# Sparse attention, one core: the next pair's gate product in step 4 and its rotation in step 6, on every engine

## The chip, the cores and the metric

The kernel runs on one core of a Trainium2 chip, in float32 throughout. The metric is the device time of one execution in microseconds (us); a lower time is better. The times of the kernel before are those of three executions. Engines are named as in the profile: PE is TensorE (PEld its weight loads), DVE is VectorE, ACT is ScalarE, POOL is GpSimd, SP is the engine that issues the weight transfers.

## What is computed

The program is a stack of transformer layers on 512 tokens of width 1024. The layer that matters here is the third mixer, a sparse attention with 16 query heads in 4 key/value groups. Cut to what matters:

```python
def nsa_mixer(h, positions, w_in, cmp_pos, w_cmp_k1, w_cmp_k2, w_cmp_v1, w_cmp_v2, w_out):
    q, k_cmp, v_cmp, k_slc, v_slc, k_win, v_win, g_branch, gate = jnp.split(h @ w_in, splits, axis=-1)
    q = rope(q.reshape(B, S, NSA_HEADS, d), positions).reshape(B, S, KV, G, d)
    ...
    o_c, o_s = lax.map(one_block, (q_blocks, starts))     # compressed and selected branches
    ...
    o_w = banded_attention(q, rope(k_win.reshape(kv_shape), positions), v_win.reshape(kv_shape),
                           NSA_WINDOW, NSA_BLOCK_Q)
    g = jax.nn.sigmoid(g_branch.astype(jnp.float32)).reshape(B, S, KV, G, 3).astype(h.dtype)
    o = g[..., 0:1] * o_c + g[..., 1:2] * o_s + g[..., 2:3] * o_w
    return (o.reshape(B, S, NSA_WIDTH) * jax.nn.silu(gate)) @ w_out
```

Each pair of heads needs two products of the hidden state `h` with weights before its attention can be finished: its query, which is then rotated by position (rope), and its gate, which multiplies the pair's output.

## The kernel before, in words

The 16 heads are worked as 8 pairs. A pair has 17 units (`nsa_units`, line 214): unit 0 is the compressed branch of both heads; units 1 to 8 are the selected branch and units 9 to 16 the window branch, in each the query blocks j = 0 to 3 of 128 rows, first for one head, then for the other. The scores of such a unit are (j+1)*128 columns wide, so units 3 and 4 have 256 columns, units 5 and 6 have 384, and units 7 and 8 have 512. All 136 units run through one software pipeline, `attend`, of which each engine has its own copy, and in which each step starts one unit:

- PE (line 804): what is inserted at this step, then the scores of unit `step` (line 1142; 1138 for the compressed branch), the product with the values for unit `step`-3 (line 1160, both heads at once, at every second unit), and the four or fewer transpositions of the probabilities of unit `step`-2 (line 840), for which it waits until DVE has normalised that unit.
- DVE (line 2117): `maxima` adds the mask and takes the row maxima of unit `step` (line 2140), and `normalise` divides unit `step`-1 by its sum (lines 2338 and 2339). In a step that has an insert the order is normalise, insert, maxima; in another it is maxima, normalise.
- ACT (line 1540): insert, copy of the transposed probabilities of unit `step`-2 (line 1566), exponential of unit `step` (line 1555).

No scheduler reorders anything: each engine's queue holds its instructions in the order in which this code is written, and the engines meet at semaphores. The inserts are a table by step number, the same on all three engines. For pair p, with base = 17p, it holds at base+2 the query product of pair p+1, at base+4 its rotation (`turn`), at base+6 its gate product, at base+9 a product for values or keys, and for every second pair at base+11 the rotation of the keys. Pair 6 has nothing at base+9, pair 7 nothing at all.

What each insert is:

- `query`: PE multiplies h (8 blocks of 128) with the query weights, 16 matmul instructions of 512 columns (line 709). DVE takes the result out as `raw` and as `raw` times the cosine (lines 2081, 2082).
- `turn`: PE waits until the query's tile is free, and multiplies `raw` with a constant 128x128 matrix (line 709, `psum<-raw,cst`, 2 matmul instructions). DVE multiplies the result with the sine, waits for that, adds it to the cosine part and waits for that too (lines 2090, 2092). ACT has nothing here.
- `gate`: PE multiplies h with the gate weights, 16 matmul instructions again (line 709). ACT takes a tanh of it (line 1538), and DVE combines tanh and product (line 2114).

The products alternate between two PSUM banks, and the scores use three. The gate of pair p+1 goes into the buffer that pair p-1 used for its output, which DVE writes in step base+3 (line 2194).

Of the kernel before, what the change touches and what calls it, by code (L numbers as in the profile page):

```python
# [236 lines left out]
def build(nc, A, out, tables, const):  # L237

    ctx = ExitStack()
    with ctx:  # L240
# [432 lines left out]
        def _(pe):  # L673
# [333 lines left out]
            def query_tiles(raw_tiles, slots_of):  # L1007

                def query(pair):
                    slots_of[pair] = open_slot(2)  # L1010
                    raw_tiles[pair] = product(w8(slots_of[pair], 0), h_lat, KT, first_of_slot=True)

                def gate(pair):
                    product(w8(slots_of[pair], P), h_lat, KT)

                def turn(pair):
                    evacuated(raw_tiles[pair])
                    rotated(raw[:, 0, :])
                return query, gate, turn
# [43 lines left out]
            def nsa():  # L1063
# [29 lines left out]
                query, gate, turn = query_tiles({}, {})  # L1093

                def key_tile(kv):
                    keys[kv] = product(w8(open_slot(2), 0), h_lat, KT, first_of_slot=True)

                def key_turn(kv):
                    evacuated(keys[kv])
                    rotated(raw[:, 0, :])  # L1100

                def value_tile(kv):
                    value_tiles[kv] = tokens_tile(open_slot(2), P, range(TT), True)
# [61 lines left out]
                inserts = {}  # L1165
                for pair in range(7):
                    kv = pair // 2 + 1
                    base = 17 * pair
                    inserts[base + 2] = [lambda pair=pair: query(pair + 1)]
                    inserts[base + 4] = [lambda pair=pair: turn(pair + 1)]  # L1170
                    inserts[base + 6] = [lambda pair=pair: gate(pair + 1)]
                    if pair < 6 and pair % 2 == 0:
                        inserts[base + 9] = [lambda kv=kv: value_tile(kv)]
                    if pair < 6 and pair % 2:
                        inserts[base + 9] = [lambda kv=kv: key_tile(kv)]
                        inserts[base + 11] = [lambda kv=kv: key_turn(kv)]
# [305 lines left out]
        def _(act):  # L1482
            n = Counts(NAMES + ["tile"])

            def next_tile():
                tile = Tile(n.of["tile"])
                tile.at = TB[tile.bank]
                return tile
# [5 lines left out]
            def done(tile):  # L1494
                act.wait_ge(S["tile_done"], tile.done)
# [193 lines left out]
            def nsa():  # L1689
                for i in range(2):  # L1690
                    for c in range(2):
                        puts = []
                        for odd in range(2):
                            half = slice(64 * odd, 64 * odd + 64)
                            puts += [(nsa_x[i][0:64, 2 * c + odd, :], lambda bank, half=half: bank[half, :]),
                                     (nsa_x[i][64:P, 2 * c + odd, 0:T - 1], lambda bank, half=half: bank[half, 1:T])]
                        copy_tile(*puts)
                tile = next_tile()
                done(tile)
                nc.scalar.activation(nsa_g.rearrange("p j g -> p (j g)"), tile.at[:, 0:TT * 48], ACT.Exp, scale=-1.0  # L1700
                                     ).then_inc(tile_used[tile.bank], 1)
                act.wait_ge(S["zeros_ready"], n.take("zeros_ready"))
                for i in range(2):
                    bias = copy_tile((nsa_bias[:, i:i + 1], lambda bank: bank[:, 0:1]))
                    tile = next_tile()
                    done(tile)
                    evacuated(bias)
                    hidden = tile.at[:, 0:P].rearrange("p (k n) -> p k n", n=32)[:, :, 0:NSA_NC]
                    if i == 0:
                        s = nc.scalar.activation(nsa_hid[:, :, 0:NSA_NC], hidden, ACT.Silu, bias=nsa_bias[:, 0:1])  # L1710
                    else:
                        for r in range(4):
                            s = nc.scalar.activation(nsa_hid_v[:, :, r, 0:NSA_NC], hidden, ACT.Silu, bias=nsa_bias[:, 1:2])
                    s.then_inc(tile_used[tile.bank], 1)
                skip(1)
                copy_tile((nsa_kc[0:64, :, 0:32], lambda bank: bank[0:64, 0:P].rearrange("p (k n) -> p k n", n=32)),
                          (nsa_kc[64:P, :, 32:64], lambda bank: bank[64:P, 0:P].rearrange("p (k n) -> p k n", n=32)))
                copy_tile(*[(nsa_vc[r // 2][32 * r:32 * r + 32, :, 64 * (r % 2):64 * (r % 2) + 64],
                             lambda bank, r=r: bank[32 * r:32 * r + 32, 0:256].rearrange("p (k d) -> p k d", d=64))
                            for r in range(4)])  # L1720

                def key_tile(kv):
                    skip(1)

                def key_turn(kv):
                    skip(1)
                    act.wait_ge(S["rope_ready"], n.of["rope_ready"].up(1))
                    k = nsa_k[kv % 2]
                    nc.scalar.activation(k[0][64:P, 1, :], k[0][0:64, 0, :], ACT.Copy)
                    nc.scalar.activation(k[1][0:64, 0, :], k[1][64:P, 1, :], ACT.Copy  # L1730
                                         ).then_inc(S["spread_ready"], n.give("spread_ready"))

                def value_tile(kv):
                    tile = next_tile()
                    done(tile)
                    for b in range(2):
                        v = nc.scalar.activation(nsa_v[kv % 2][b],
                                                 tile.at.rearrange("p (j d) -> p j d", d=P)[:, :, 64 * b:64 * b + 64], ACT.Copy)
                    v.then_inc(tile_used[tile.bank], 1)

                def query(pair):
                    skip(1)

                def gate(pair):
                    gate_tanh(nsa_sig[:, pair % 2, :])

                def turn(pair):
                    skip(1)
                    n.of["rope_ready"].up(1)

                key_turn(0)
                value_tile(0)
                query(0)
                gate(0)
                turn(0)
                inserts = {}
                for pair in range(7):
                    kv = pair // 2 + 1
                    base = 17 * pair
                    inserts[base + 2] = [lambda pair=pair: query(pair + 1)]  # L1760
                    inserts[base + 4] = [lambda pair=pair: turn(pair + 1)]
                    inserts[base + 6] = [lambda pair=pair: gate(pair + 1)]
                    if pair < 6 and pair % 2 == 0:
                        inserts[base + 9] = [lambda kv=kv: value_tile(kv)]
                    if pair < 6 and pair % 2:
                        inserts[base + 9] = [lambda kv=kv: key_tile(kv)]
                        inserts[base + 11] = [lambda kv=kv: key_turn(kv)]
                inserts[17 * 2] = [lambda: skip(1)]
                attend(nsa_units(), -1.0, inserts=inserts)
# [212 lines left out]
        def _(dve):  # L1982
# [312 lines left out]
            def nsa():  # L2295
# [33 lines left out]
                def gate(pair):  # L2329
                    gate_tile(nsa_gate[:, pair % 2, :], nsa_sig[:, pair % 2, :], next_tile())  # L2330

                def turn(pair):
                    rotate([(every, nsa_q[:, pair % 2, :])], taken[0])
# [24 lines left out]
                inserts = {}  # L2358
                for pair in range(7):
                    kv = pair // 2 + 1  # L2360
                    base = 17 * pair
                    inserts[base + 2] = [lambda pair=pair: query(pair + 1)]
                    inserts[base + 4] = [lambda pair=pair: turn(pair + 1)]
                    inserts[base + 6] = [lambda pair=pair: gate(pair + 1)]
                    if pair < 6 and pair % 2 == 0:
                        inserts[base + 9] = [lambda kv=kv: value_tile(kv)]
                    if pair < 6 and pair % 2:
                        inserts[base + 9] = [lambda kv=kv: key_tile(kv)]
                        inserts[base + 11] = [lambda kv=kv: key_turn(kv)]
                inserts[17 * 2] = [lambda: mod_columns(3, col("norm_g", 24, 8))]  # L2370
                attend(nsa_units(), SCALE64, causal_mask, pair_out(lambda u: nsa_gate[:, u["pair"] % 2, :]),
                       inserts=inserts, weigh=weigh)
# [473 lines left out]
```

## Time and profile before

| | |
|---|---|
| median of 3 executions | 3048.13 us |
| lowest and highest | 3045.56 and 3053.22 us |
| span of the profiled execution, first to last instruction | 3043.8 us |
| sparse attention with its 8 pairs, in the span | about 702 to 1062 us |
| PE busy in 702 to 1062 us | 337.95 us |
| DVE busy there | 208.87 us |
| ACT busy there | 135.47 us |

The profiled execution has no timed figure of its own beside its span; the span lies 4.3 us under the median, which is the part of an execution before its first and after its last instruction, and the difference between one execution and the next. The idle times of PE that the profile gives in its waits are short: in the attention they are a few tenths of a microsecond each, but for some that return with every pair or every second pair. One pair takes 46.9 us where it has the value product in its step 9, and about 50.8 us where it has the key product there and the key rotation in step 11.

### The profile page before, as it was taken

What the parts mean: (1) busy time and instruction counts of PE and PEld (TensorE: products, weight loads), DVE (VectorE), ACT (ScalarE), POOL (GpSimd) and SP (SyncE); (2) the same over time, 40 slices, a digit from 0 to 9 for tenths busy, and PEclk for the clock granted to TensorE, in tenths of its full rate; (3) what the DMA queues carried; (4) which work ended last, traced back from release to release, by engine and by line L of the source; (5) the groups of instructions that cost most, each with busy time, mean ns of one, the idle gap of its engine ahead of it and who ended that gap; (6) DMA issues with size and microseconds to landing.
All of it is one profiled execution on the core that took longest, in us unless ns stands there. A gap on an engine that the chain in (4) does not pass through costs nothing.

```text
span 3043.8 us, 32692 instructions
## 1 busy us (share of the span) xinstructions
PE 2856.9 (94%) x11819; PEld 1879.8 (62%) x11819; DVE 1362.8 (45%) x2676; ACT 673.7 (22%) x1588; POOL 1071.6 (35%) x574
## 2 busy tenths in 40 slices
PE   6899999999999999998889978999999999999997
PEld 5455544475555544554557546578888544688886
DVE  7333366314555723334645155445365322433454
ACT  2232134122333411323223122211100100211101
POOL 4783484088370008805830000287000583000000
PEclk7999999989999999999898988999999999999999
DMA  7342342244231024322310100244222343222221
GB/s 235 119 128 79 105 127 72 82 136 118 77 97 35 15 83 128 114 70 77 93 46 14 55 14 14 90 153 144 87 89 87 125 158 104 69 83 91 89 87 66
DMA packets 244976, 278.21 MB, mean 91 GB/s; under 512 B 39251, under 2 KB 217696, under 8 KB 244736
## 3 DMA queue, kind: packets, MB, share of 16 engines
q1 hardware_dynamic: 215872, 175.56, 18.8%
q0 software_dynamic: 28224, 100.86, 10.3%
q8 instruction: 71, 1.16, 0.2%
q10 hardware_dynamic: 768, 0.30, 0.0%
q14 instruction: 41, 0.34, 0.0%
HBM read 274.59 MB, written 2.10 MB: 91 GB/s over the span
## 4 chain that ended last, share of the span: by engine, by line
PE 85%; DVE 6%; DMA 3%; issue 2%; ACT 2%; SPq 1%; POOL 1%; DVEq 0%; ACTq 0%; POOLq 0%
PE psum L709 26%; PE psum L1315 24%; PE psum L866 11%; PE psum L852 3%; PE psum L736 3%; PE psum L840 3%; PE psum L1142 2%; PE psum L1190 2%; PE psum L751 1%; PE psum L1160 1%; PE psum L990 1%; PE psum L991 1%; DMA ring<-in_ffn_w_gate 1%; PE psum L1282 1%; PE psum L1195 1%
## 5 line engine op out<-in xcount | busy, mean ns | idle before, releaser
L709 PE MATMUL psum<-h,ring 128*128 128x512 f32 (+1 forms) x1808 | 772.3, 585 | 23.3 <-ACT h L1531 16.6
L636 POOL DMA_DIRECT2D ada_ring<-in_ada_w x192 | 114.7, 597 | 1446.7 <-DVE gains L2044 1223.5
L709 PEld LDWEIGHTS psum<-h,ring 128*128 128x128 f32 x1808 | 343.3, 193 | 417.4 <-issue 407.0
L648 POOL TENSOR_SCALAR ada_ring<-ada_ring,cond 128x1024 f32<-128x1024 f32 x168 | 481.9, 2869 | 8.6 <-POOL ada_sum L652 1.9
L652 POOL TENSOR_TENSOR ada_sum<-ada_sum,ada_ring 128x1024 f32<-128x1024 f32 x168 | 395.8, 2356 | 14.9
L866 PE MATMUL psum<-og,ring 128*128 128x512 f32 x768 | 334.6, 595 | 2.3 <-DVE og L2574 2.0
L1315 PE MATMUL psum<-og,arena 128*128 128x256 f32 x1152 | 258.6, 379 | 1.7 <-ACT probs L1882 1.7
L866 PEld LDWEIGHTS psum<-og,ring 128*128 128x128 f32 x768 | 145.1, 191 | 183.0 <-issue 179.5
L1315 PEld LDWEIGHTS psum<-og,arena 128*128 128x128 f32 x1152 | 218.7, 190 | 32.1 <-issue 2.4
L1315 PE MATMUL psum<-h,ring 128*128 128x256 f32 x768 | 178.3, 383 | 0.9 <-ACT h L1531 0.9
L1555 ACT ACTIVATE psum<-psum,neg_max 128x256 f32<-128x256 f32 (+4 forms) x288 | 150.1, 521 | 111.8 <-DVE neg_max L2126 85.4
L1566 ACT ACTIVATE probsT<-psum 128x128 f32<-128x128 f32 (+3 forms) x232 | 104.2, 449 | 300.3 <-PE psum L840 299.5
L1315 PEld LDWEIGHTS psum<-h,ring 128*128 128x128 f32 x768 | 145.6, 191 | 26.9 <-ACT h L1531 4.9
L1599 ACT ACTIVATE sq<-x 128x512 f32<-128x512 f32 x63 | 39.7, 630 | 428.9 <-DVE x L2206 232.7
L1882 ACT ACTIVATE probs<-psum 128x256 f32<-128x256 f32 x132 | 50.5, 383 | 369.7 <-PE psum L1315 369.7
L2664 DVE SCALAR_TENSOR_TENSOR x<-psum,mods,x 128x256 f32<-128x256 f32 x168 | 81.2, 483 | 112.0 <-PE psum L1315 110.8
L840 PE MATMUL psum<-cst,arena 128*128 128x128 f32 x608 | 112.3, 286 | 20.1 <-ACT probsT L1566 10.8
L2206 DVE SCALAR_TENSOR_TENSOR x<-psum,mods,x 128x512 f32<-128x512 f32 x48 | 36.0, 751 | 205.1 <-PE psum L866 204.6
L2140 DVE CUSTOM_DVE_ANT_0 psum<-psum,cst 128x128 f32<-128x128 f32 (+1 forms) x192 | 94.6, 499 | 72.6 <-PE psum L991 33.9
L852 PEld LDWEIGHTS psum<-probsT,arena 128*128 128x128 f32 x704 | 91.5, 196 | 38.7 <-issue 15.5
L1505 ACT ACTIVATE arena<-psum 128x512 f32<-128x512 f32 (+4 forms) x100 | 55.4, 557 | 268.9 <-PE psum L709 234.6
L1315 PE MATMUL psum<-h,arena 128*128 128x256 f32 x480 | 113.4, 379 | 0.0
(332 smaller groups left out, 3885.7 us busy)
## 6 DMA issues: line engine op xcount, KB each, us to landing
ada_ring<-in_ada_w POOLq DMA_DIRECT2D x192, 512.0 KB, 4.2
ring<-in_ffn_w_gate SPq DMA_DIRECT2D x22, 1024.0 KB, 5.4
ring<-in_ffn_w_up SPq DMA_DIRECT2D x22, 1024.0 KB, 5.4
ring<-in_ffn_w_down SPq DMA_DIRECT2D x16, 1024.0 KB, 4.9
ring<-in_sc_w_in SPq DMA_DIRECT2D x12, 1024.0 KB, 5.2
ring<-in_mla_w_in SPq DMA_DIRECT2D x10, 1024.0 KB, 5.5
ring<-in_mla_w_out SPq DMA_DIRECT2D x8, 1024.0 KB, 5.0
ring<-in_swa_w_in SPq DMA_DIRECT2D x16, 512.0 KB, 5.3
```

Of the source, the lines that this page charges most:

```text
L636: pool.dma_start(ada_ring[:, i % 2, :], w[k * P:(k + 1) * P, first(part)]).then_inc(arrived[i % 2], n.give(f"ada_in{i % 2}", 16))
L648: step = nc.gpsimd.tensor_scalar(piece, ada_ring[:, i % 2, :], c, None, ALU.mult)
L652: step = nc.gpsimd.tensor_tensor(total, total, piece, ALU.add)
L709: m = pe.matmul(tile.at[:, part], lhs(k), rhs(k), start=(k == 0), stop=(k == K - 1))
L736: m = pe.matmul(tile.at[:, i * width:(i + 1) * width], h[:, k, j * P:(j + 1) * P], w8(slot, first, width)(k), start=(k == 0), stop=(k == K ...
L840: m = pe.transpose(bank[:, i * P:(i + 1) * P], p[:, block_at:block_at + P], ident)
L852: m = pe.matmul(o[:, q * P:(q + 1) * P], v(u, key), pT[:, i * P:(i + 1) * P], start=begin, stop=last, skip_group_check=True)
L866: m = pe.matmul(out_tiles[c].at, w8(out_slots[0], P * (c % 2))(k), og[:, k * T:(k + 1) * T], start=(k == 0), stop=(k == KT - 1))
L1315: last = pe.matmul(out, weights[:, k, :], moving[:, k, :], start=begins and k == 0, stop=True, skip_group_check=True)
L1555: e = nc.scalar.activation(scored, scored, ACT.Exp, bias=neg_max[:, step % 4, g:g + 1], scale=scale, accum_out=row_sum[:, step % 4, g:g + 1])
L1566: c = nc.scalar.activation(probsT[:, i % 2, 0:w], PB[:, 0:w], ACT.Copy)
L2140: last = nc.vector.tensor_tensor_reduce(s[:, at:at + w], s[:, at:at + w], mask(u), -scale, floor, ALU.add, ALU.min, neg_max[:, b, g:g + 1])
```

## The change

In the table of inserts the second and third entries change places: the gate product goes from base+6 to base+4, and the rotation from base+4 to base+6. This is done in the same way in the copies of PE (line 1170), ACT (line 1761) and DVE (line 2363), for pairs 0 to 6. No instruction is added or taken away, and the queues of SP and POOL stay as they are.

```diff
                     inserts[base + 2] = [lambda pair=pair: query(pair + 1)]
-                    inserts[base + 4] = [lambda pair=pair: turn(pair + 1)]
-                    inserts[base + 6] = [lambda pair=pair: gate(pair + 1)]
+                    inserts[base + 4] = [lambda pair=pair: gate(pair + 1)]
+                    inserts[base + 6] = [lambda pair=pair: turn(pair + 1)]
                     if pair < 6 and pair % 2 == 0:
                         inserts[base + 9] = [lambda kv=kv: value_tile(kv)]
```

On PE, steps 4 to 6 of the first pair, before. The `h,ring` product is the gate, `raw,cst` the rotation, L1142 scores, L840 transpositions, L1160 values:

```order
L709 MATMUL psum<-raw,cst 128x512
L1142 MATMUL psum<-arena 128x256
L840 MATMUL psum<-cst,arena 128x128
L1142 MATMUL psum<-arena 128x384
L1160 MATMUL psum<-probsT,arena 64x128 x2
L840 MATMUL psum<-cst,arena 128x128 x2
L709 MATMUL psum<-h,ring 128x512 x8
```

The same place on PE after the change:

```order
L709 MATMUL psum<-h,ring 128x512 x8
L1142 MATMUL psum<-arena 128x256
L840 MATMUL psum<-cst,arena 128x128
L1142 MATMUL psum<-arena 128x384
L1160 MATMUL psum<-probsT,arena 64x128 x2
L840 MATMUL psum<-cst,arena 128x128 x2
L709 MATMUL psum<-raw,cst 128x512
```

The long product moved ahead of the two short steps, and the single rotation behind them.

On DVE, from the insert of step 4 to the maxima of step 6, before. L2090 and L2092 are the rotation, L2114 the gate, L2140 maxima, L2338 and L2339 normalising:

```order
L2090 TENSOR_TENSOR psum<-psum,rope 128x512
L2092 TENSOR_TENSOR arena<-tmp,psum 128x512
L2140 ISA psum,neg_max<-psum,cst 128x256
L2140 ISA neg_max 128x1
L2140 ISA psum,neg_max<-psum,cst 128x384
L2140 ISA neg_max 128x1
L2338 RECIPROCAL row_inv<-row_sum 128x1
L2339 TENSOR_SCALAR arena<-psum,row_inv,arena 128x256
L2338 RECIPROCAL row_inv<-row_sum 128x1
L2339 TENSOR_SCALAR arena<-psum,row_inv,arena 128x384
L2114 SCALAR_TENSOR_TENSOR arena<-arena,psum 128x512
L2140 ISA psum,neg_max<-psum,cst 128x384
```

The same place on DVE after the change:

```order
L2114 SCALAR_TENSOR_TENSOR arena<-arena,psum 128x512
L2140 ISA psum,neg_max<-psum,cst 128x256
L2140 ISA neg_max 128x1
L2140 ISA psum,neg_max<-psum,cst 128x384
L2140 ISA neg_max 128x1
L2338 RECIPROCAL row_inv<-row_sum 128x1
L2339 TENSOR_SCALAR arena<-psum,row_inv,arena 128x256
L2338 RECIPROCAL row_inv<-row_sum 128x1
L2339 TENSOR_SCALAR arena<-psum,row_inv,arena 128x384
L2090 TENSOR_TENSOR psum<-psum,rope 128x512
L2092 TENSOR_TENSOR arena<-tmp,psum 128x512
L2140 ISA psum,neg_max<-psum,cst 128x384
```

The gate's one instruction now stands ahead of the maxima of units 4 and 5, and the rotation's two stand between the normalising of unit 5 and the maxima of unit 6. On ACT the tanh moved in the same way, ahead of the copies and exponentials of steps 4 and 5.

## Rows read from the trace of the kernel before

**Rows 1.** The page: busy time of each engine, share of the span.

```profile
PE 2856.9 (94%) x11819; PEld 1879.8 (62%) x11819; DVE 1362.8 (45%) x2676; ACT 673.7 (22%) x1588; POOL 1071.6 (35%) x574
```

**Rows 2.** Waits of PE, 702 to 1062 us: total us, times, longest us.

```profile
PE psum L840 <- ACT probsT L1566: 10.8, 12, 2.2
PE psum L840 <- DVE arena L2339: 7.1, 6, 1.2
```

**Rows 3.** Timeline of PE, one pair: start us, us, line, count [idle before].

```profile
850.71 0.63 PE L840 MATMUL psum<-cst,arena 128*128 128x128 f32 x4 [1.20 <-DVE arena L2339]
851.18 7.03 PE L709 MATMUL psum<-h,ring 128*128 128x512 f32 x16
...
861.40 1.02 PE L709 MATMUL psum<-raw,cst 128*128 128x512 f32 x2
...
864.18 7.03 PE L709 MATMUL psum<-h,ring 128*128 128x512 f32 x16
871.05 0.81 PE L1142 MATMUL psum<-arena 128*128 128x384 f32 x2
871.70 0.38 PE L840 MATMUL psum<-cst,arena 128*128 128x128 f32 x2
...
873.84 1.02 PE L1142 MATMUL psum<-arena 128*128 128x512 f32 x2
874.94 0.52 PE L840 MATMUL psum<-cst,arena 128*128 128x128 f32 x3
875.29 7.03 PE L709 MATMUL psum<-h,ring 128*128 128x512 f32 x16
```

**Rows 4.** Timeline of DVE in the same steps 4 to 8.

```profile
863.75 0.69 DVE L2092 TENSOR_TENSOR arena<-tmp,psum 128x512 f32<-128x512 f32 x1
864.63 0.43 DVE L2140 CUSTOM_DVE_ANT_0 psum<-psum,cst 128x256 f32<-128x256 f32 x1 [0.20 <-DVE arena L2092]
...
864.98 0.60 DVE L2140 CUSTOM_DVE_ANT_0 psum<-psum,cst 128x384 f32<-128x384 f32 x1
...
866.59 0.16 DVE L2338 RECIPROCAL row_inv<-row_sum 128x1 f32<-128x1 f32 x1
...
871.95 0.69 DVE L2114 SCALAR_TENSOR_TENSOR arena<-arena,psum 128x512 f32<-128x512 f32 x1 [4.49 <-ACT arena L1538]
872.56 0.56 DVE L2140 CUSTOM_DVE_ANT_0 psum<-psum,cst 128x384 f32<-128x384 f32 x1
...
873.91 0.16 DVE L2338 RECIPROCAL row_inv<-row_sum 128x1 f32<-128x1 f32 x1
874.11 0.68 DVE L2339 TENSOR_SCALAR arena<-psum,row_inv,arena 128x384 f32<-128x384 f32 x1
```

**Rows 5.** Timeline of DVE just ahead of those, the rotation's first instruction.

```profile
863.02 0.69 DVE L2090 TENSOR_TENSOR psum<-psum,rope 128x512 f32<-128x512 f32 x1
```

**Rows 6.** Timeline of ACT in the same steps.

```profile
865.15 0.45 ACT L1555 ACTIVATE psum<-psum,neg_max 128x256 f32<-128x256 f32 x1 [1.88 <-DVE neg_max L2140]
...
865.88 0.55 ACT L1555 ACTIVATE psum<-psum,neg_max 128x384 f32<-128x384 f32 x1
...
873.21 0.56 ACT L1555 ACTIVATE psum<-psum,neg_max 128x384 f32<-128x384 f32 x1 [0.71 <-DVE neg_max L2140]
```

**Rows 7.** Timeline of PE after the first two of three key rotations, step 11.

```profile
789.37 0.33 PE L840 MATMUL psum<-cst,arena 128*128 128x128 f32 x1 [2.21 <-ACT probsT L1566]
789.53 0.81 PE L1142 MATMUL psum<-arena 128*128 128x384 f32 x2
...
890.50 0.33 PE L840 MATMUL psum<-cst,arena 128*128 128x128 f32 x1 [2.21 <-ACT probsT L1566]
890.67 1.39 PE L1142 MATMUL psum<-arena 128*128 128x384 f32 x2
```

**Rows 8.** Stretches: start:end and length in us, PE busy, granted clock, DMA share, GB/s.

```profile
890.40:894.40 4.00, 3.90 (x13) 0.57 0.41 131
```

**Rows 9.** Timeline of PE, the first pair's query product.

```profile
702.60 8.73 PE L709 MATMUL psum<-h,ring 128*128 128x512 f32 x16
```

More of the change, by code:

```diff
@@ L1760, in nsa @@
                     inserts[base + 2] = [lambda pair=pair: query(pair + 1)]
-                    inserts[base + 4] = [lambda pair=pair: turn(pair + 1)]
-                    inserts[base + 6] = [lambda pair=pair: gate(pair + 1)]
+                    inserts[base + 4] = [lambda pair=pair: gate(pair + 1)]
+                    inserts[base + 6] = [lambda pair=pair: turn(pair + 1)]
                     if pair < 6 and pair % 2 == 0:
@@ L2362, in nsa @@
                     inserts[base + 2] = [lambda pair=pair: query(pair + 1)]
-                    inserts[base + 4] = [lambda pair=pair: turn(pair + 1)]
-                    inserts[base + 6] = [lambda pair=pair: gate(pair + 1)]
+                    inserts[base + 4] = [lambda pair=pair: gate(pair + 1)]
+                    inserts[base + 6] = [lambda pair=pair: turn(pair + 1)]
                     if pair < 6 and pair % 2 == 0:
```

## The prediction, made before the changed kernel ran

> **What bounds the kernel now.** I read the page's busy times first. TensorE is busy for 2856.9 us of the span, 94%, and VectorE for 45% [rows 1]. So what counts is whether TensorE has work at each moment, and an instruction that moves on another engine is worth what it does to TensorE's gaps. Second, the waits of TensorE inside the sparse attention: 12 waits on ScalarE's copies for 10.8 us and 6 on VectorE's normalising for 7.1 us, the longest 2.2 and 1.2 us [rows 2]. Third, the timeline of one pair, engine by engine, in steps 4 to 8. There TensorE goes from the rotation at 861.40 to the gate product at 864.18 and, once that ends at 871.05, through the small work of steps 6 to 8 to the product of step 9 at 875.29 [rows 3]. There is next to nothing left to fill. The reader should see two things in it. The gate product occupies TensorE for 6.87 us (864.18 to 871.05), and VectorE is idle for 4.49 us of it, waiting for the tanh of that product [rows 3, 4]: whatever VectorE was late with by 864.18 is made up there for nothing. And between two products VectorE has a chain of its own, maxima, then the exponential on ScalarE, then normalising, which TensorE needs two steps later.
>
> **What the change moves.** Nothing is added or removed. TensorE's own rows are the same, so its sum of work is unchanged: cost nothing by itself. Queues of SP and POOL are not touched, and the value product in step 9 stays behind both inserts, so its weights are asked for at the query product as before. The gate's buffer is free in time: VectorE writes the output that uses it in step 3, ahead of step 4 in its own queue. The rotation needs `raw`, which VectorE has written seven microseconds earlier. These edits I cost at nothing.
>
> What is left is what stands behind the gate product, before the next product can cover it. Before: the gate's tail (tanh, then one VectorE instruction) and steps 6 to 8. The rotation's tail on VectorE lies inside the gate product. After: the gate's tail, steps 4 and 5, the rotation's tail and steps 6 to 8, all between the end of the gate product and the product of step 9. I work both sides with zero at the end of the gate product, which is 871.05 in the rows.
>
> *TensorE's side, if it waited for nobody.* The five rows of steps 4 and 5 and the rotation took 861.40 to 864.18, 2.78 us, in any order. Scores of unit 6 take 0.65 (871.05 to 871.70), so the transposition of unit 4 is reached at 3.43. From there to the scores of unit 8 it is 2.14 (871.70 to 873.84), so 5.57. These scores hold TensorE for 0.86 us: 1.02 less the 0.16 by which a row's end overlaps the next (the product lasts 7.03 and is followed after 6.87) [rows 3]. So TensorE asks for the probabilities of unit 6 at 6.43. Before, it asked at 874.70 and began at 874.94: 0.24 us of waiting.
>
> *The side of VectorE and ScalarE.* Gate instruction at 0.90 (871.95), next instruction 0.61 later (872.56), so the maxima of unit 4 at 1.51 and of unit 5 0.35 later, 1.86 (864.63, 864.98) [rows 4]. ScalarE starts the exponential of unit 4 0.52 after its maxima (865.15 after 864.63), 2.03, and that of unit 5 0.73 after that (865.88), 2.76 [rows 4, 6]. The reciprocal of unit 5 comes 0.71 later (866.59), 3.47; the multiplication 0.20 later (873.91 to 874.11), 3.67; it lasts 0.68 and lets the next start after 0.60, by the same overlap of 0.08 as at 871.95 (0.69, next after 0.61) [rows 4, 6]. So the rotation's first instruction is at 4.27, although TensorE gave it its input at about 3. Its second comes 0.73 later (863.02, 863.75), 5.00, and the maxima of unit 6 after 0.88 (864.63), since both waits must be passed: 5.88 [rows 4, 5]. Exponential of unit 6 at +0.65 (872.56, 873.21), 6.53; reciprocal at +0.70, 7.23; multiplication at +0.20, 7.43. The maxima of unit 7 stand between, as they did before, and are in these distances. TensorE's transposition starts 0.83 after that multiplication (874.11, 874.94), at 8.26, and the product of step 9 0.35 after it, at **8.61** [rows 3, 4, 6].
>
> So TensorE waits from 6.43 to 8.26, 1.83 us instead of 0.24. In sum: the same work took 2.78 + 4.24 = 7.02 us before (861.40 to 864.18, 871.05 to 875.29) [rows 3], and takes 8.61 after, **1.59 us more per pair**. The transposition of unit 4 is ready at about 3.5 against 3.43, which is hidden in this wait. What is late next, at step 9 and after, lies under that step's product in pairs 0 to 5, as before; in pair 6 there is no product in step 9, but the distances from unit 6's multiplication on are those of before, so the shift is carried and not enlarged. Seven pairs give **7 x 1.59 = 11.1 us**. The ends for the unknown wait: below, the 0.24 us that is there already, so nothing is added; above, 2.21 us, the wait behind the key rotation in step 11, where VectorE's rotation also has no product behind it and ScalarE has two copies more [rows 7], which would give 7 x (2.21 - 0.24) = 13.8 us. I keep 1.83, near that row and built of rows in the same steps.
>
> What could be gained: of the time between the rotation and the gate product nothing stands as a wait, and the 0.24 us before step 9's product is 1.7 us over seven pairs. That is the whole gain in reach.
>
> *The clock.* After the second key rotation and its 2.21 us without work TensorE's clock was 0.57 in the following 4 us, part of it at 1.2 instead of 2.4 GHz, and scores of 384 columns took 1.39 instead of 0.81 us; after the first, with the same 2.21 us, it did not fall [rows 7, 8]. The waits of 1.2 us, one ahead of the query product in six pairs, left it up: the product behind such a wait takes 7.03 us [rows 2, 3]. The new wait of 1.83 us lies between the two. A product that runs partly at 1.2 GHz took 8.73 instead of 7.03 us, 1.70 more [rows 3, 9]. I take no further fall in the likeliest case, since half of the longer waits went without one, and a few as a rival. The Trainium skill, in "TensorE: Matmul & The Clock Gate", section "A second HAM failure mode: psum-queue depth-cycling", says that frequent short idle times between groups of matmuls are enough to make the clock swing between its two levels. By that every one of the seven waits would be a candidate, and the sum 11.1 + 7 x 1.7 = 23 us and not 11.1.
>
> **The rivals.** *The clock falls behind the new wait* in three or more of the seven pairs. For it: rows 7 and 8. Against it: shorter waits leave it up, and the rows on both sides of the new wait are long, dense ones. It gives 3059.2 + 3 x 1.7 = 3064.3 us, with all seven 3071.
>
> *The wait is about half of what I add up.* Each link (0.52, 0.65, 0.70, 0.83 us) is a distance between two starts in one place, where part of it may have been another instruction in front. If the chain from the gate instruction to unit 6 is 0.8 us shorter, each pair costs 0.8 and the kernel is at 3053.7 us.
>
> *The cover holds, and it is not slower.* Place: the transposition of unit 6. It decides whether its probabilities come before 6.43 or after; my chain would have to be 1.83 us shorter, that is, VectorE would have to begin the rotation when TensorE delivers it, near 3, and not behind the normalising of unit 5. Its queue order speaks against that, and VectorE has hardly a free moment between 0.90 and 7.43. Then the 0.24 us goes too: 3048.1 - 1.7 = 3046.4 us. The Trainium skill, in "Perfetto Trace Analysis", section "Identifying the Most-Contended Engine", judges by the most occupied engine. By that rule, as the work of TensorE is unchanged, the time would stay at 3048, which is this rival.
>
> *Faster by more than 0.3%* would need 9 us. The waits of TensorE on both other engines in the whole attention sum to 17.9 us [rows 2], most of them in steps that do not change. The one way I see is that key rotations no longer meet a fall of the clock, which is worth little and is chance.
>
> **How the numbers follow.** The profiled span of 3043.8 us becomes 3043.8 + 11.1 = 3054.9; it stands 4.3 us under the median of 3048.13, so the median becomes **3059.2 us**, a ratio of 1.0037. Chances: forecast 0.62, clock rival 0.15, half the wait 0.12, cover holds 0.09, faster 0.02. What a measurement of this kernel can tell from no change is about 0.3%, 9.1 us, and three executions of before lie 7.7 us apart. The forecast lies only 2 us over that bound, so I give an eighth of its 0.62 to "same", with the half-wait and the cover: faster 0.02, same 0.28, slower 0.70. The range leaves out the cover and the far end of the clock: from 3051, where a quarter of the added wait is there, to 3066, the forecast and four falls of the clock.
>
> **What would show it.** In the profile of the changed kernel: a wait of TensorE before the transposition of unit 6, in all of pairs 0 to 6, put down to VectorE's line 2339 or to ScalarE behind it, near 1.8 us; some 12 us more of TensorE's idle time in the attention; the rotation's first instruction on VectorE right behind the normalising of unit 5, some 4.3 us after the gate product's end; and the distance from one query product to the next 1.6 us longer (46.9 us becomes 48.5). The value and key products keep 7.0 to 7.3 us unless the clock falls. I am wrong if that wait is under 0.8 us, if the maxima of unit 6 come much before 5.9 us, or if products after the wait take 8.7 us.

## The result and the profile after

| | before | after |
|---|---|---|
| median | 3047.92 us (16 executions) | 3057.51 us (16 executions) |
| lowest to highest | 3038.54 to 3056.54 us | 3052.22 to 3066.86 us |
| ratio after to before | | 1.0036, 95% interval 1.0026 to 1.0047 |
| profiled execution | span 3043.8 us | 3057.59 us, span 3055.8 us |

The changed kernel is slower by 9.6 us, against the 11.1 us of the forecast. Single executions of each kernel spread over 15 to 18 us, so the cause has to be read in the trace, where the same steps repeat to within 0.02 us unless the clock falls in them.

The page's busy times, the line that answers to [rows 1]:

```profile
PE 2857.8 (94%) x11819; PEld 1880.0 (62%) x11819; DVE 1367.2 (45%) x2676; ACT 672.5 (22%) x1588; POOL 1071.5 (35%) x574
```

TensorE's busy time grew by 0.9 us, with 12 us more of span: it is waiting that was added. Waits of TensorE in 702 to 1075 us of the kernel after (total us, times, longest us), to be held against [rows 2]:

```profile
PE psum L840 <- DVE arena L2339: 17.9, 13, 1.5
PE psum L840 <- ACT probsT L1566: 10.8, 12, 2.2
```

VectorE's normalising is waited for 13 times instead of 6, and for 10.8 us more. The seven new waits are one in each of pairs 0 to 6, each of 1.53 or 1.54 us. Timeline of TensorE in one pair, steps 4 to 9, the rows that answer to [rows 3] (start us, us, line, count, idle before):

```profile
865.20 0.59 PE L1142 MATMUL psum<-arena 128*128 128x256 f32 x2
...
867.12 1.02 PE L709 MATMUL psum<-raw,cst 128*128 128x512 f32 x2
867.99 0.81 PE L1142 MATMUL psum<-arena 128*128 128x384 f32 x2
868.70 0.41 PE L840 MATMUL psum<-cst,arena 128*128 128x128 f32 x2
...
870.87 1.02 PE L1142 MATMUL psum<-arena 128*128 128x512 f32 x2
873.44 0.52 PE L840 MATMUL psum<-cst,arena 128*128 128x128 f32 x3 [1.54 <-DVE arena L2339]
873.79 7.03 PE L709 MATMUL psum<-h,ring 128*128 128x512 f32 x16
```

The gate product ends at 865.20, where the scores of unit 4 begin. Unit 6's probabilities are transposed 8.24 us after that, and the next product starts after 8.59. VectorE in the same steps, answering to [rows 4] and [rows 5]:

```profile
866.09 0.69 DVE L2114 SCALAR_TENSOR_TENSOR arena<-arena,psum 128x512 f32<-128x512 f32 x1 [6.06 <-ACT arena L1538]
866.70 0.43 DVE L2140 CUSTOM_DVE_ANT_0 psum<-psum,cst 128x256 f32<-128x256 f32 x1
...
869.44 0.69 DVE L2090 TENSOR_TENSOR psum<-psum,rope 128x512 f32<-128x512 f32 x1
870.17 0.69 DVE L2092 TENSOR_TENSOR arena<-tmp,psum 128x512 f32<-128x512 f32 x1
871.05 0.57 DVE L2140 CUSTOM_DVE_ANT_0 psum<-psum,cst 128x384 f32<-128x384 f32 x1 [0.20 <-DVE arena L2092]
...
872.62 0.68 DVE L2339 TENSOR_SCALAR arena<-psum,row_inv,arena 128x384 f32<-128x384 f32 x1
```

Here one sees the change at work. Under the gate product VectorE now idles for 6.06 us, where it idled for 4.49 [rows 4]. Behind it VectorE goes from the gate instruction to the rotation with pauses of about 0.1 us, and the rotation starts at 869.44, 1.3 us after TensorE finished its part of it (867.12 and 1.02 long): it does not wait for TensorE but for the maxima and the normalising of units 4 and 5 ahead of it in its own queue.

I use one measure for all kernels: the distance from the query product of pair 3 to that of pair 4, a pair with a value product. It was 804.26 to 851.18 (the latter in [rows 3]), 46.92 us, and is 799.62 to 848.10, 48.48 us. The first of the two rows before, then both rows after:

```profile
804.26 7.03 PE L709 MATMUL psum<-h,ring 128*128 128x512 f32 x16
```

```profile
799.62 7.03 PE L709 MATMUL psum<-h,ring 128*128 128x512 f32 x16
...
848.10 7.03 PE L709 MATMUL psum<-h,ring 128*128 128x512 f32 x16
```

Seven times the difference of 1.56 is 10.9 us.

The whole attention grew by less in these two profiles. From its first compressed scores to the first matmul of the output projection, before and then after:

```profile
701.38 1.10 PE L1138 MATMUL psum<-arena 128*128 128x64 f32 x8 [2.02 <-DVEq L2095]
...
1064.05 2.74 PE L866 MATMUL psum<-og,ring 128*128 128x512 f32 x6
```

```profile
695.29 1.10 PE L1138 MATMUL psum<-arena 128*128 128x64 f32 x8 [2.02 <-DVEq L2095]
...
1065.87 2.74 PE L866 MATMUL psum<-og,ring 128*128 128x512 f32 x6
```

That is 362.67 and 370.58 us, 7.9 more and not 10.9. The missing 3 us are the clock: before, the first query product ran partly at 1.2 GHz and took 8.73 us [rows 9], 1.70 more than its 7.03 us of after, and two of the three key rotations were followed by a fall of the clock where after has one. The third of before, which [rows 7] leave out, is one of the two: the scores behind its wait take 1.49 us instead of 0.81.

```profile
988.14 0.33 PE L840 MATMUL psum<-cst,arena 128*128 128x128 f32 x1 [2.21 <-ACT probsT L1566]
...
989.81 1.49 PE L1142 MATMUL psum<-arena 128*128 128x384 f32 x2
```

These falls come and go from profile to profile. That of the first query product, which follows a wait of 2.02 us (the row at 701.38), has nothing to do with the edit: in the profiles below where that product also stands in step 2 it takes between 7.03 and 8.09 us. The other 4 us between the two spans lie outside the attention, and what makes them is not shown.

### The profile page after: what moved, and what is told of

Its sections match the earlier page's. It is cut to its first block, busy times and chain, and to the rows that moved or that the text cites. A ratio compares the mean times of both kernels' runs of the same rounds, so it can differ in the third digit from the quotient of the medians.

```text
span 3055.8 us, 32692 instructions
## 1 busy us (share of the span) xinstructions
PE 2857.8 (94%) x11819; PEld 1880.0 (62%) x11819; DVE 1367.2 (45%) x2676; ACT 672.5 (22%) x1588; POOL 1071.5 (35%) x574
## 4 chain that ended last, share of the span: by engine, by line
PE 82%; DVE 7%; DMA 3%; issue 3%; ACT 2%; POOL 1%; SPq 1%; DVEq 0%; POOLq 0%; ACTq 0%
PE psum L709 26%; PE psum L1315 24%; PE psum L866 11%; PE psum L852 3%; PE psum L736 3%; PE psum L840 2%; PE psum L1190 2%; PE psum L751 1%; PE psum L1142 1%; DMA ring<-in_ffn_w_up 1%; PE psum L990 1%; PE psum L991 1%; PE psum L1160 1%; DMA ring<-in_ffn_w_gate 1%; PE psum L1282 1%
## 5 line engine op out<-in xcount | busy, mean ns | idle before, releaser
L840 PE MATMUL psum<-cst,arena 128*128 128x128 f32 x608 | 111.9, 285 | 30.6 <-DVE arena L2339 17.9
L2140 DVE CUSTOM_DVE_ANT_0 psum<-psum,cst 128x128 f32<-128x128 f32 (+1 forms) x192 | 94.4, 498 | 70.5 <-PE psum L991 33.9
L1315 PE MATMUL psum<-og,ring 128*128 128x256 f32 x400 | 99.7, 393 | 18.1 <-DVE arena L2638 18.1
L852 PEld LDWEIGHTS psum<-probsT,arena 128*128 128x128 f32 x704 | 91.5, 196 | 38.7 <-ACT probsT L1563 15.4
```

What stands on the lines that cost most here:

```text
L840: m = pe.transpose(bank[:, i * P:(i + 1) * P], p[:, block_at:block_at + P], ident)
L852: m = pe.matmul(o[:, q * P:(q + 1) * P], v(u, key), pT[:, i * P:(i + 1) * P], start=begin, stop=last, skip_group_check=True)
L1315: last = pe.matmul(out, weights[:, k, :], moving[:, k, :], start=begins and k == 0, stop=True, skip_group_check=True)
L2140: last = nc.vector.tensor_tensor_reduce(s[:, at:at + w], s[:, at:at + w], mask(u), -scale, floor, ALU.add, ALU.min, neg_max[:, b, g:g + 1])
```

## The experiments

The theory: between the gate product's end and the next product, VectorE's chain (gate, maxima, rotation, maxima, normalising) is longer than TensorE's own work, and each tail (the work left on the other engines after TensorE's own part of an insert) that the change moved into this stretch adds what no product covers. The rivals: only the gate's place matters, only the rotation's place matters, VectorE has slack, or the clock pays for it. The first four kernels ran on one chip, the next three on another, the last two on a third, each group with its own runs of the kernel before.

### Half of the change: the gate product alone

```diff
-                    inserts[base + 4] = [lambda pair=pair: turn(pair + 1)]
-                    inserts[base + 6] = [lambda pair=pair: gate(pair + 1)]
+                    inserts[base + 4] = [lambda pair=pair: turn(pair + 1), lambda pair=pair: gate(pair + 1)]
```

> Half of the change: the gate product goes to step 4, the rotation stays there, directly ahead of it, so its tail on VectorE lies under the gate product. The wait counted here is TensorE's before the transposition of unit 6, and the path is from the gate product's end to the product of step 9. Theory (uncovered VectorE chain): no wait beyond some 0.2 us at unit 6's transposition; instead the gate's tail is late for the transposition of unit 4, ready at 3.5 us, wanted at 2.6, so 0.9 us there, and the path with the rotation's 0.86 ahead of it is 7.86 against 7.02: +0.84 us per pair, +5.9 us in all, about 3054. Rival (only the gate's place matters): the full +1.57 us per pair, +11 us. Rival (only the rotation's place matters): 0.

Measured: ratio 1.0016 (1.0006 to 1.0027), 4.8 us slower; pair distance 47.62 us, +0.70 where +0.84 was expected. TensorE's timeline (the line of a normalising is 2337 in this kernel and the next, since their text is shorter):

```profile
816.30 0.59 PE L1142 MATMUL psum<-arena 128*128 128x256 f32 x2
...
819.81 0.41 PE L840 MATMUL psum<-cst,arena 128*128 128x128 f32 x2 [0.77 <-DVE arena L2337]
...
822.84 0.49 PE L840 MATMUL psum<-cst,arena 128*128 128x128 f32 x3
```

The wait has gone from unit 6, where 0.49 us of transposing starts right behind the scores, to unit 4, where it is 0.77 us: ready 3.51 us after the product's end (816.30 to 819.81), as the 3.5 expected. The 0.2 us allowed for at unit 6 did not appear, which makes up the miss of 0.14 us. Both single-place rivals fall, for neither 0 nor 1.57 us was measured.

### The other half: the rotation alone

```diff
-                    inserts[base + 4] = [lambda pair=pair: turn(pair + 1)]
-                    inserts[base + 6] = [lambda pair=pair: gate(pair + 1)]
+                    inserts[base + 6] = [lambda pair=pair: gate(pair + 1), lambda pair=pair: turn(pair + 1)]
```

> The other half: the gate product stays in step 6 and the rotation comes directly behind it in the same step. Theory (uncovered VectorE chain): gate instruction 0.90, rotation 1.51 and 2.24, maxima of unit 6 at 3.12, its multiplication at 4.67, transposition at 5.50 after the gate product's end, wanted at 4.5: 1.0 us of waiting at unit 6, +0.75 us per pair, +5.3 us in all, about 3053. With the other half (+0.84) this makes up the whole +1.59. Rival (only the gate's place matters): 0. Rival (only the rotation's place matters): +1.57 us per pair, +11 us.

Measured: ratio 1.0020 (1.0009 to 1.0031), 7.7 us between the medians; pair distance 47.83 us, +0.91 where +0.75 was expected. TensorE's timeline from the end of the gate product at 820.27:

```profile
820.27 1.02 PE L709 MATMUL psum<-raw,cst 128*128 128x512 f32 x2
...
825.78 0.52 PE L840 MATMUL psum<-cst,arena 128*128 128x128 f32 x3 [0.83 <-DVE arena L2337]
826.13 7.31 PE L736 MATMUL psum<-ring,h 128*128 128x128 f32 x64
```

The transposition of unit 6 comes 5.51 us after the product, 5.50 was expected. The two halves cost 0.70 and 0.91, together 1.61 us a pair; the whole change costs 1.56. The match is closer than the mechanism gives. Behind the gate product the rotation adds 0.76 us, as expected: the stretch up to the next product takes 5.86 us (820.27 to 826.13) where the same work took 4.24 [rows 3] and 0.86 for TensorE's part of the rotation. The other 0.15 us or so arises ahead of the gate product, in steps 4 and 5, which take 2.08 us without the rotation in front of them instead of 1.92; the whole change keeps those steps behind the gate product and doesn't pay this.

So each half exposes a part of the chain: with the gate ahead of steps 4 and 5 its tail is late for unit 4, and with the rotation behind the gate product its tail is late for unit 6.

### VectorE's part of the rotation taken away from there

In the table of VectorE alone, from the changed kernel:

```diff
-                    inserts[base + 6] = [lambda pair=pair: turn(pair + 1)]
+                    inserts[base + 9] = [lambda pair=pair: turn(pair + 1)]
                     if pair < 6 and pair % 2 == 0:
-                        inserts[base + 9] = [lambda kv=kv: value_tile(kv)]
+                        inserts[base + 9] += [lambda kv=kv: value_tile(kv)]
...
```

The line of the key product gets the same `+=`.

> The changed kernel, with VectorE's two rotation instructions alone taken from step 6 to step 9, where they lie under the value or key product (in pair 6 nothing covers them); TensorE and ScalarE keep the changed order. Theory: the wait at unit 6's transposition goes from 1.54 us to 0.2 or less in pairs 0 to 5, the path from gate product to step 9's product falls from 8.6 to 6.9 to 7.0 us, and the kernel is back at the time of before, 0 to +2 us of it. Rival (the place of TensorE's own products costs it, or the clock): the 11 us stay.

Measured: ratio 1.0000 (0.9991 to 1.0009); pair distance 46.79 us, 0.13 under the kernel before. TensorE's and ScalarE's order is that of the changed kernel. TensorE, with the gate product's end at 863.45, and then its waits from 695 us to the end of the attention (of four rows the largest three):

```profile
869.13 1.02 PE L1142 MATMUL psum<-arena 128*128 128x512 f32 x2
870.00 0.52 PE L840 MATMUL psum<-cst,arena 128*128 128x128 f32 x3
```

```profile
PE psum L840 <- ACT probsT L1566: 10.8, 12, 2.2
PE psum L840 <- DVE arena L2339: 7.1, 6, 1.2
PE psum L1160 <- ACT probsT L1566: 4.2, 9, 1.4
```

The seven waits are gone and the first two rows are those of [rows 2]. In pair 6, where step 9 has no product, the rotation shows up as one wait of 1.39 us, two steps later, in the third row. This settles that the place of TensorE's products is harmless by itself, and that in the changed order the two VectorE instructions carry the loss. It does not contradict the 0.70 us of the gate alone: here TensorE's part of the rotation (0.86 us) still stands ahead of unit 4's transposition, and covers the gate's tail as it does in the changed kernel.

One thing more moved: the normalising and the maxima of step 6 changed places, since a step without an insert has the other order. By an estimate that is worth a tenth of a microsecond a pair: without the two instructions, 0.73 and 0.88 us [rows 4, 5], but with the old order, unit 6 could be transposed 8.24 - 1.61 = 6.63 us after the gate product, and its transposition started at 6.55 here (863.45 to 870.00). The next experiment has no such side effect.

### A longer and a shorter rotation

From the changed kernel, one addition more in the queries' rotation:

```diff
-                    rotate([(every, nsa_q[:, pair % 2, :])], taken[0])
+                    rotate([(every, tmp[:, 1, :]), (every, nsa_q[:, pair % 2, :])], taken[0])
```

> The changed kernel, with one more VectorE addition of 128x512 (into a buffer that nobody reads) inside the rotation of step 6. Theory: the chain has no slack, so the wait at unit 6's transposition grows by the whole 0.61 us, to 2.15, and the kernel by 7 x 0.61 = 4.3 us over the changed one (and by one more addition of the first pair's rotation, ahead of the loop); if the clock falls behind waits of that length, some pairs show a product of 8.7 us. Rival (VectorE has slack there): the added work disappears and the time is that of the changed kernel.

Measured: ratio 1.0087 (1.0071 to 1.0103); pair distance 49.09 us, 0.61 over the changed kernel: exactly the instruction that was added. The waits are 2.13 or 2.14 us now. And the clock falls behind four of the seven. Two products of TensorE that follow such a wait:

```profile
782.07 8.73 PE L709 MATMUL psum<-h,ring 128*128 128x512 f32 x16
...
890.47 7.03 PE L709 MATMUL psum<-h,ring 128*128 128x512 f32 x16
```

The granted clock behind one wait with a fall and one without (start:end, length, busy of PE, PEld, DVE, ACT, POOL, clock, DMA share, GB/s):

```profile
781.70:785.70 4.00, 3.98 (x8) 1.91 (x9) 2.33 (x6) 1.17 (x4) 0.00 (x0) 0.58 0.18 43
841.00:845.00 4.00, 3.97 (x36) 4.00 (x37) 2.35 (x6) 1.19 (x4) 3.59 (x3) 1.00 0.59 182
```

The kernel lies 26 us over the one before, where 15.4 (11.1 of the forecast and 4.3) was expected without falls. The falls behind these waits add some 6 (1.63, 1.70, 1.62 and 1.13 us, each from the end of the wait to the next transposition that waited for ScalarE, against the same stretch in the profile after), and the attention as a whole took 382.62 us (703.35 to 1085.97), 20 more than before. The last 6 us lie outside it and are not explained.

The other way, the changed kernel without the multiplication:

```diff
-                settle(nc.vector.tensor_tensor(tile.at, tile.at, rope[:, 1, :], ALU.mult))
+                if sine:
+                    settle(nc.vector.tensor_tensor(tile.at, tile.at, rope[:, 1, :], ALU.mult))
```

with `sine` false for the queries.

> The changed kernel without the multiplication with the sine (line 2090) in the rotation of the queries, so one VectorE instruction and its wait less in step 6; the queries are rotated wrongly by that, and all else is the same. Theory: the chain is 0.73 us shorter, so the wait at unit 6's transposition falls from 1.54 to 0.8 us and the path from gate product to step 9's product from 8.6 to 7.9: 5 us under the changed kernel, 5 to 6 us over the one before. Rival (TensorE waits for something else there): the wait stays at 1.5 us.

Measured: pair distance 47.77 us, +0.85 over before and 0.71 under the changed kernel; seven waits of 0.81 us, as in this row:

```profile
869.97 0.52 PE L840 MATMUL psum<-cst,arena 128*128 128x128 f32 x3 [0.81 <-DVE arena L2340]
```

The device time is less clear: ratio 1.0002 (0.9987 to 1.0017), 1.5 us and not 5 to 6. In its profile the attention took 366.96 us, 4.3 over before: 7 x 0.85 = 6.0, less the 1.70 us by which the first query product of before was stretched by the clock [rows 9] and this one, 7.03 us long, was not. So the waits follow the chain one for one, and the total of this run says no more than that the kernel is faster than the changed one: by its interval it may be as fast as the one before.

### The rotation in step 6, but ahead of the product

```diff
-                    inserts[base + 4] = [lambda pair=pair: turn(pair + 1)]
-                    inserts[base + 6] = [lambda pair=pair: gate(pair + 1)]
+                    inserts[base + 6] = [lambda pair=pair: turn(pair + 1), lambda pair=pair: gate(pair + 1)]
```

> From the kernel before: the rotation goes to step 6 too, directly ahead of the gate product, which stays in step 6. Theory (what counts is whether a long product stands directly behind the rotation): its tail is covered as before, the wait at unit 6's transposition stays at 0.1 to 0.2 us, and the distance from one query product to the next stays 46.9 us with a value product in it, so the time is that of before. Rival (the rotation in step 6 is what costs, whatever stands behind it): +0.8 us per pair at least, +5 us or more.

Measured: ratio 1.0001 (0.9984 to 1.0017); pair distance 47.07 us (802.88 to 849.95), +0.15. Against the second experiment only the order of two inserts in one step differs, and 0.76 us a pair with it. The step number of the rotation costs 0.15 us, in steps 4 and 5, as in the second experiment; whether a long product stands directly behind it decides the rest. TensorE goes through the stretch behind the gate product (its end at 822.91) with no wait for unit 6 that the profile lists:

```profile
822.91 0.81 PE L1142 MATMUL psum<-arena 128*128 128x384 f32 x2
...
825.70 1.02 PE L1142 MATMUL psum<-arena 128*128 128x512 f32 x2
826.79 0.52 PE L840 MATMUL psum<-cst,arena 128*128 128x128 f32 x3
```

### The same rule applied to the keys, and to unit 0

The key rotation of step 11 leaves 2.21 us three times [rows 7], and by the theory for the same reason. From the kernel before, on all engines:

```diff
-                    inserts[base + 2] = [lambda pair=pair: query(pair + 1)]
+                    if pair in (4, 6):
+                        inserts[base] += [lambda pair=pair: query(pair + 1)]
+                    else:
+                        inserts[base + 2] = [lambda pair=pair: query(pair + 1)]
...
-                        inserts[base + 11] = [lambda kv=kv: key_turn(kv)]
-                inserts[17 * 2] = [lambda: mod_columns(3)]
+                        inserts[base + 17] = [lambda kv=kv: key_turn(kv)]
+                inserts[17 * 2] += [lambda: mod_columns(3)]
```

> From the kernel before, on all engines: the rotation of the keys goes from step 11 of its pair to step 0 of the next, directly ahead of a long product; in pairs 4 and 6 that is their query product, moved from step 2 to step 0, in pair 2 the product for the modulation columns that is there already. Theory: the three waits of 2.2 us behind step 11 go, and with them the falls of the clock behind them, at 1.2 us each; in steps 0 to 3 of pairs 4 and 6, where the query product no longer covers, up to 1 us comes back. 4 to 8 us faster than before, about 0.9980. Rival (the wait only moves: VectorE's rotation and ScalarE's two copies are late for steps 0 to 2 instead): no gain.

Measured: ratio **0.9971** (0.9959 to 0.9983), 9.7 us faster, somewhat more than expected. Waits of TensorE in the attention (1569 and 2345 are here the lines of the copy and of the normalising, 1566 and 2339 before):

```profile
PE psum L840 <- ACT probsT L1569: 5.1, 11, 0.5
PE psum L840 <- DVE arena L2345: 4.8, 4, 1.2
PE psum L1160 <- ACT probsT L1569: 4.7, 14, 0.6
```

The longest wait on ScalarE is 0.5 us instead of 2.2. Of the waits of 1.2 us two are gone as well, in pairs 4 and 6, where the query product now covers unit 0: that is what I had not counted. The clock did not fall once between 699 and 1052 us:

```profile
699.00:1052.00 353.00, 335.97 (x1874) 200.49 (x1875) 214.11 (x628) 138.10 (x418) 139.56 (x73) 1.00 0.24 66
```

Not all of the gain is covered waits. The attention is 10.8 us shorter than in the profile before (699.50 to 1051.41, 351.9 us, against 362.67). The three kinds of waits listed sum to 14.6 us; over the whole attention before they sum to 20.9, which makes 6.3. The other 4.4 us are falls of the clock that the profile before had and this one has not. Two of them lay behind key rotations, where the way to the next pair's first scores took 7.25 us (890.50 to 897.75) and 7.32 us (988.14 to 995.46), and 5.95 us in profiles without the fall. The third, of 1.70 us, is the first query product's, which the edit doesn't touch.

That second find was then tried for all pairs, with the key rotation moved and alone. In both the other query products go one step earlier:

```diff
-                    inserts[base + 2] = [lambda pair=pair: query(pair + 1)]
+                    inserts[base + 1] = [lambda pair=pair: query(pair + 1)]
```

> The kernel with the key rotation in step 0 of the next pair (and the query product of pairs 4 and 6 there too), and on all engines the other query products one step earlier, in step 1. There VectorE's long chain of unit 0 (the compressed branch) lies under the product. Theory: the 1.2 us waits for unit 0's probabilities ahead of the query product, of which the kernel with the moved key rotation has three in front of a query product and one in pair 7, fall to the one of pair 7, so 3 x 1.2 = 3.6 us less, or somewhat less if part comes back behind the product; no product is left without work beside it. About 3 us under the kernel with the key rotation moved alone, 0.996 of the one before. Rival (the wait is only moved behind the product): no gain over that kernel.

> From the kernel before, the query product alone goes from step 2 to step 1 on all engines. Theory: the six waits of 1.2 us at unit 0's transposition fall to the one of pair 7 that has no query product, 5 x 1.2 = 6 us at most; what is late behind the product, the chain of unit 1, may give 0.4 us of each back: 3 to 6 us faster, about 0.9985. Rival: no change.

Measured: with both, ratio **0.9955** (0.9939 to 0.9970), 12.3 us faster than before; alone 0.9991 (0.9978 to 1.0004), 3.8 us between the medians and unclear by the interval. In both profiles one wait of 1.2 us is left, that of pair 7; here with both:

```profile
PE psum L1160 <- ACT probsT L1569: 6.6, 18, 0.6
PE psum L840 <- ACT probsT L1569: 4.6, 10, 0.5
...
PE psum L1149 <- ACT probsT L1569: 1.3, 1, 1.3
PE psum L840 <- DVE arena L2345: 1.2, 1, 1.2
```

Against the kernel with the key rotation moved alone, 3.6 us of waits on VectorE are gone, and 2.7 us come back as waits on ScalarE's copies, of 0.6 us at most but for one of 1.3 us: so most of it was only moved, and of the 3 us expected the two profiles show 1.4. The step from the one kernel to the other is smaller than the spread of either, and they ran on different chips; that the last is the faster of the two rests on its attention in one profile each, 699.52 to 1049.98, 350.5 us, against 351.9 us.

## Why the prediction was right

- **The path behind the gate product.** Forecast: transposition of unit 6 at 8.26, next product at 8.61. Measured 8.24 and 8.59. Every link of the chain held (measured, with the forecast in brackets): gate instruction at 0.89 (0.90), rotation at 4.24 (4.27), maxima of unit 6 at 5.85 (5.88), its multiplication at 7.42 (7.43). That the chain may simply be added from start-to-start distances of other steps was the point that I had left open as the half-wait rival; it fell.
- **The wait itself** was put at 1.83 us by the distance between wanted and ready; the profile lists 1.54. Two small things explain it: the profile counts from the end of the scores row, which overlaps by 0.16, and TensorE reached the scores of unit 8 0.1 us late (5.67 for 5.57), in the main by the transposition of unit 4, which the sum named and did not carry. The path's length was not touched by either.
- **Per pair and in all.** +1.59 forecast, +1.56 measured; 11.1 and 9.6 us, with an interval of the ratio that holds both. Pair 6 carried the shift without enlarging it.
- **The pair distance** of 48.5 came out as 48.48.
- **The clock.** No product behind the seven new waits of 1.54 us ran at the lower level in the profile after, and four of seven did with 2.13 us. That the forecast took this rightly was in part luck. It counted one fall behind two of the waits of 2.21 us and left out the third, which had a fall too; in the nine profiles that have these waits a fall follows 14 of 27. Nor did it use that the 8.73 us of [rows 9] stand behind a wait of 2.02 us (the row at 701.38), the length nearest to 1.83. And it gives the waits of 1.2 us to six query products, and there are five: the sixth is in pair 7, which has none. The Trainium skill ("TensorE: Matmul & The Clock Gate", section "A second HAM failure mode: psum-queue depth-cycling") tells of a kernel in which frequent short idle times between groups of matmuls made the clock swing between its two levels. Behind the seven waits of 1.54 us the profile after shows nothing of it; behind four of seven waits 0.6 us longer the clock did fall.
- **The cover rival and the occupancy rule.** The Trainium skill, in "Perfetto Trace Analysis", section "Identifying the Most-Contended Engine", takes the engine with the highest occupancy as the one to optimise first. It does not say that the time stays when that engine's work does; the prediction read this into it. Here TensorE's busy time was the same within 0.9 us while the kernel lost 9.6, so occupancy can't price a change that only reorders.
- **What the sum did not separate** is what each move costs alone. From the kernel before, the gate's move costs 0.70 us a pair and the rotation's 0.91, of which 0.15 lies ahead of the gate product. These are not shares of the whole: take VectorE's part of the rotation out of the changed kernel, and all 1.56 us go.
- **One reading of the rows** was short: the waits in the whole attention sum to 20.9 us before and not 17.9, with a third kind, on ScalarE's copies for the product with the values (3.0 us), that [rows 2] don't show. Nothing in the forecast rests on it.

## What to carry to other kernels

In a software pipeline with a long product and short work on other engines, a short operation with a long tail on VectorE or ScalarE belongs directly ahead of the long product, not behind it, if TensorE needs what stands behind that tail before the next long product: order decided 0.76 us a pair here with the same steps and instructions. Before moving such an insert, add up the chain of starts on the other engine from the end of one product to the beginning of the next and hold it against TensorE's own work in that stretch; an engine that is busy for 45% of the span can be without any slack there. Then look for the same pattern elsewhere in the table: the repeated waits of the kernel before pointed to a version 0.3% faster, and with the query products moved as well the ratio was 0.9955, though part of either gain is falls of the clock that did not occur.

## What the runs showed of the hardware

How TensorE's clock answers to a short wait was not what I would have guessed: the seven waits of 1.54 us in the profile after cost nothing beyond themselves, and the seven of 2.13 us in that with the longer rotation were followed in four cases by a fall from 2.4 to 1.2 GHz, with 8.73 instead of 7.03 us for a product behind one. So 0.6 us more of waiting cost up to 2.3 us where it met a fall. The waits of 2.21 us behind the key rotations were followed by a fall in 14 cases of 27, over the nine profiles that have them, and the wait of 2.02 us ahead of the first pair in 3 profiles of 9. That is one profile of each kernel. Whether falls begin at some length between 1.54 and 2.02 us, and whether the length of the wait alone decides, no run shows.
